# One 64-row matmul per head in attention scores and RWKV matrices, in place of one 128-row matmul on zero-masked operands

**Trace summary.** How to read it: one execution, slowest core, us unless ns; L and a number is a source line. 1 busy time by engine, 2 the same in 40 slices (tenths; PEclk the granted TensorE clock), 3 DMA queues, 4 the chain that set the end, 5 groups by cost and what they waited for, 6 DMA issues and landing times.

```text
span 2095.6 us, 25603 instructions
## 1 busy us (share of the span) xinstructions
PE 1984.0 (95%) x11064; PEld 1477.4 (71%) x11064; DVE 486.6 (23%) x1024; ACT 229.4 (11%) x485; POOL 11.6 (1%) x24
## 2 busy tenths in 40 slices
PE   6999899998999989999998899999999999999996
PEld 3776668886888877787887766666666666577653
DVE  1244344313000033455423310000111000200103
ACT  0120002101000022200310200000000000000001
POOL 0000000000000000000000000000000000000000
PEclk8999999999999999999999899999999999999999
DMA  9436453332243343201130599999999999988794
GB/s 390 177 102 241 163 204 142 127 132 121 102 180 125 155 161 123 101 21 43 54 129 1 239 420 421 421 421 421 421 421 421 421 420 421 421 327 297 265 413 169
DMA packets 73567, 510.97 MB, mean 244 GB/s; under 512 B 9202, under 2 KB 10674, under 8 KB 11892
## 3 DMA queue, kind: packets, MB, share of 16 engines
q1 hardware_dynamic: 72820, 508.76, 61.4%
q0 software_dynamic: 640, 0.66, 0.1%
HBM read 507.68 MB, written 1.70 MB: 243 GB/s over the span
## 4 chain that ended last, share of the span: by engine, by line
PE 54%; DMA 5%; DVE 2%; ACT 0%; SPq 0%; issue 0%; ACTq 0%; DVEq 0%
PE bank L583 22%; PE bank L1033 10%; PE bank L1047 7%; DMA area<-in_moe 5%; PE bank L1057 5%; PE bank L900 3%; PE bank L783 1%; PE bank L1068 1%; PE bank L781 1%; PE bank L923 1%; PE bank L1040 1%; PE bank L773 1%; DVE area L1455 1%; SPq L499 0%; PE bank L752 0%; PE bank L753 0%
## 5 line engine op out<-in xcount | busy, mean ns | idle before, releaser
L583 PE MATMUL bank<-hT,area 128*128 128x256 f32 (+1 forms) x2080 | 461.4, 382 | 8.8 <-DVE hT L1458 8.8
L583 PEld LDWEIGHTS bank<-hT,area 128*128 128x128 f32 (+1 forms) x2080 | 392.9, 190 | 72.6 <-issue 11.5
L583 PE MATMUL bank<-area,mixer 128*128 128x256 f32 (+1 forms) x1408 | 309.5, 375 | 1.0 <-ACT mixer L1407 1.0
L583 PEld LDWEIGHTS bank<-area,mixer 128*128 128x128 f32 (+1 forms) x1408 | 256.6, 188 | 51.1 <-issue 20.6
L1033 PE MATMUL bank<-area,mixer 128*64 128x256 f32 x2240 | 255.2, 381 | 5.8 <-DMA area<-in_moe 5.8
L1453 DVE TENSOR_TENSOR hT<-hT,bank 128x256 f32<-128x256 f32 x154 | 64.8, 421 | 720.5 <-ACT hT L1384 581.0
L1033 PEld LDWEIGHTS bank<-area,mixer 128*64 128x64 f32 x2240 | 161.5, 137 | 98.5 <-issue 31.3
L1047 PE MATMUL bank<-area,hT 128*128 128x512 f32 x336 | 154.1, 601 | 0.5 <-ACT hT L1414 0.5
L1057 PE MATMUL bank<-area,hT 128*64 128x512 f32 x560 | 127.7, 598 | 2.8 <-DMA area<-in_moe 2.3
L1047 PEld LDWEIGHTS bank<-area,hT 128*128 128x128 f32 x336 | 61.4, 190 | 72.4 <-issue 71.0
L596 PE MATMUL bank<-area,cS 128*32 128x256 f32 x768 | 93.3, 402 | 18.6 <-DMA area<-in_ada 18.5
(11 more groups left out here) (287 smaller groups left out, 1446.5 us busy)
## 6 DMA issues: line engine op xcount, KB each, us to landing
area<-in_moe SPq DMA_DIRECT2D x336, 1024.0 KB, 24.9
area<-in_mix SPq DMA_DIRECT2D x62, 1024.0 KB, 4.9
area<-in_ada SPq DMA_DIRECT2D x48, 1024.0 KB, 6.9
area<-in_dense SPq DMA_DIRECT2D x33, 1024.0 KB, 6.8
cst<-in_cst SPq DMA_DIRECT2D x1, 2125.5 KB, 11.6
xT<-in_xT SPq DMA_DIRECT2D x1, 1024.0 KB, 21.1
out_yT<-xT SPq DMA_DIRECT2D x4, 256.0 KB, 2.5
mixer<-in_wbB SPq DMA_DIRECT2D x2, 256.0 KB
```

The source lines that it names most:

```text
L583: last = mm(out, a, b, start=(n == 0), stop=(n == len(pairs) - 1), **kw)
```

**Old kernel.**

- time, median of 3 runs: 2096.61 us (2094.55 to 2096.95)
- time of the profiled execution: 2097.36 us
- its span in the trace: 2095.6 us
- TensorE busy (matmul): 1984.0 us, 95% of the span
- TensorE loading weights: 1477.4 us, 71%
- VectorE busy: 486.6 us, 23%
- ScalarE busy: 229.4 us, 11%
- mean granted TensorE clock: 0.985
- chain that ended last, named shares: TensorE 54%, DMA 5%, VectorE 2%

**Computes.**

```
# attention: 8 query heads, 2 key heads of 64; latents also read 128 cached keys
scores[j, g] = (q[j, g] @ k[g].T) * 64 ** -0.5
# RWKV: 4 heads of 64, both directions d, state S (value x key), per token t
S = S * w[t] - (S @ kk[t]) (kk[t] * a[t]).T + v[t] kt[t].T
y[t] = S @ r[t]
```

**Change tried.** Both operands stay unmasked, and each head becomes a matmul over its own 64 partitions, `[64 * g:64 * g + 64]` on weights and streamed data; the two heads' matmuls stand in turns, and each head writes a bank of its own. The scores go from 4 matmuls of 512 columns and 4 of 256 to 8 of 256 and 8 of 128. The matrices of one direction go from 4 of 512 columns and 4 of 128 (128 rows) to 8 of 256 and 4 of 128 (64 rows). In x and y the starting state is now the masked operand (`s0c`, both heads side by side, 128 columns wide), so that one 128-row matmul serves two heads, and y's other products, whose outputs are 64 partitions wide, go from head after head to the two heads in turns. On VectorE the masked copies of keys and of `KR` fall away, the state's copies double from 4 to 8, one 512-wide operation on `Tm` becomes two of 256, and the reads follow the new bank layout.

```diff
--- before.py
+++ after.py
@@ -209,10 +209,10 @@
         wbB, abB = cut(512), cut(512)
 
         cut = carver(wide, WIDE)
-        qL, kxL, kxP = cut(4, P), cut(2, 256), cut(2, P)
+        qL, kxL = cut(4, P), cut(256)
         pL, pP, pT = cut(8, 256), cut(8, P), cut(24, P)
         mneg, den, esink = cut(16), cut(16), cut(16)
-        atmp, krot, rtmp_k = cut(4, P), cut(P), cut(P)
+        atmp, rtmp_k = cut(4, P), cut(P)
 
         cut = carver(work, WORK)
         sigz = cut(2, 512)
@@ -221,13 +221,13 @@
         Bc, KcR = [cut(2, P) for _ in range(2)], [cut(2, P) for _ in range(2)]
 
         cut = carver(wide, WIDE)
-        KR = [cut(2, 2, 2, P) for _ in range(2)]
+        KR = [cut(2, 2, P) for _ in range(2)]
         MTQ = [cut(2, 2, 2, P) for _ in range(2)]
         AKQ = [cut(2, 2, 2, P) for _ in range(2)]
-        shared = 1024 * 6
+        shared = 1024 * 5
         Tm, TmT = [cut(4, P) for _ in range(2)], [cut(4, P) for _ in range(2)]
         Xs, nU = [cut(256) for _ in range(2)], [cut(256) for _ in range(2)]
-        s0c, ecr, elast = cut(4, 64), cut(4), cut(4)
+        s0c, ecr, elast = cut(4, 2, 64), cut(4), cut(4)
 
         P1 = [qT[:, 2 * d:2 * d + 2, :].rearrange("p a (b t) -> p (a b) t", b=2) for d in range(2)]
         cut = carver(wide, WIDE, shared)
@@ -673,9 +673,13 @@
                 project(l, ["decay_rate"])
                 pe.wait_ge(sem("attn_in"), l + 1)
                 for j in range(4):
-                    mm(bank[4 + j][:, :], qL[:, j, :], kxL[:, :, :], start=True, stop=True)
+                    for g in range(2):
+                        mm(bk(4 + 2 * g + j // 2, 2, 256)[:, j % 2, :], qL[64 * g:64 * g + 64, j, :],
+                           kxL[64 * g:64 * g + 64, :], start=True, stop=True)
                 for j in range(4):
-                    last = mm(bk(2 + j // 2, 2, 256)[:, j % 2, :], qT[:, j, 0:P], kxP[:, :, :], start=True, stop=True)
+                    for g in range(2):
+                        last = mm(bk(2 + g, 4, P)[:, j, :], qT[64 * g:64 * g + 64, j, 0:P],
+                                  kT[64 * g:64 * g + 64, 0:P], start=True, stop=True)
                 last.then_inc(sem("scores_done"), 1)
                 project(l, ["gate_gla", "br", "bk", "bv"])
                 pe.wait_ge(sem("probs_ready"), l + 1)
@@ -749,11 +753,15 @@
                     if d == 1:
                         pe.wait_ge(sem("mats_read"), 2 * (k - 1) + 1)
                     for c in range(2):
-                        mm(bank[2 + c][:, :], Bc[d][:, c, :], KR[d][:, c, :, :, :], start=True, stop=True)
-                        mm(bank[4 + c][:, :], KcR[d][:, c, :], KR[d][:, c, :, :, :], start=True, stop=True)
+                        for first, source in ((2, Bc), (4, KcR)):
+                            for i in range(2):
+                                half = slice(64 * i, 64 * i + 64)
+                                mm(bk(first + i, 2, 256)[:, c, :], source[d][half, c, :], KR[d][half, c, :, :],
+                                   start=True, stop=True)
                     for c in range(2):
                         for i in range(2):
-                            last = mm(bk(6, 4, P)[:, 2 * c + i, :], KR[d][:, c, 0, i, :], Bc[d][:, c, :],
+                            half = slice(64 * i, 64 * i + 64)
+                            last = mm(bk(6 + i, 2, P)[:, c, :], KR[d][half, c, 0, :], Bc[d][half, c, :],
                                       start=True, stop=True)
                     last.then_inc(sem("mats_done"), 1)
 
@@ -785,13 +793,14 @@
                         last.then_inc(sem(f"inv_TP{d}"), 1)
                 for d in range(2):
                     pe.wait_ge(sem(f"inv_T{d}"), k * LEVELS)
-                    for h in range(4):
-                        c, i = h // 2, h % 2
-                        out = bank[2 + d][:, 64 * h:64 * h + 64]
-                        pairs = [(AKQ[d][:, c, 0, i, :], Vn[:, st, 64 * h:64 * h + 64])]
+                    for c in range(2):
                         if st == 1:
-                            pairs.append((KR[d][:, c, 0, i, :], s0c[:, 2 * d + c, :]))
-                        last = acc(out, pairs)
+                            mm(bank[2 + d][:, P * c:P * c + P], KR[d][:, c, 0, :], s0c[:, 2 * d + c, :, :],
+                               start=True, stop=False, skip_group_check=True)
+                        for i in range(2):
+                            h = 2 * c + i
+                            last = mm(bank[2 + d][:, 64 * h:64 * h + 64], AKQ[d][:, c, 0, i, :],
+                                      Vn[:, st, 64 * h:64 * h + 64], start=(st == 0), stop=True, skip_group_check=True)
                     last.then_inc(sem("x_done"), 1)
                 for d in range(2):
                     pe.wait_ge(sem("xs_ready"), 2 * (k - 1) + d + 1)
@@ -801,15 +810,18 @@
                     last.then_inc(sem("u_done"), 1)
                 pe.wait_ge(sem("nu_ready"), 2 * k)
                 for c in range(2):
-                    for i in range(2):
-                        h = 2 * c + i
-                        pairs = []
+                    out = bk(6, 2, P)[:, c, :]
+                    if st == 1:
                         for d in range(2):
-                            pairs.append((Vn[:, st, 64 * h:64 * h + 64], AKQ[d][:, c, 1, i, :]))
-                            pairs.append((nU[d][:, 64 * h:64 * h + 64], MTQ[d][:, c, 1, i, :]))
-                            if st == 1:
-                                pairs.append((s0c[:, 2 * d + c, :], KR[d][:, c, 1, i, :]))
-                        last = acc(bk(6, 2, P)[64 * i:64 * i + 64, c, :], pairs)
+                            mm(out, s0c[:, 2 * d + c, :, :], KR[d][:, c, 1, :], start=(d == 0), stop=False,
+                               skip_group_check=True)
+                    for d in range(2):
+                        for source, weights in ((Vn[:, st, :], AKQ[d]), (nU[d], MTQ[d])):
+                            for i in range(2):
+                                h = 2 * c + i
+                                last = mm(out[64 * i:64 * i + 64], source[:, 64 * h:64 * h + 64], weights[:, c, 1, i, :],
+                                          start=(st == 0 and d == 0 and source is not nU[d]),
+                                          stop=(d == 1 and source is nU[d]), skip_group_check=True)
                 last.then_inc(sem("y_done"), 1)
                 if st == 0:
 
@@ -1287,9 +1299,9 @@
                 act.wait_ge(sem("max_ready"), l + 1)
                 for h in range(8):
                     j, g = h // 2, h % 2
-                    af(pP[:, h, :], bk(2 + j // 2, 4, P)[:, 2 * (j % 2) + g, :], ACT.Exp, bias=mneg[:, h:h + 1],
+                    af(pP[:, h, :], bk(2 + g, 4, P)[:, j, :], ACT.Exp, bias=mneg[:, h:h + 1],
                        scale=0.125, accum_out=den[:, h:h + 1])
-                    af(pL[:, h, :], bk(4 + j, 2, 256)[:, g, :], ACT.Exp, bias=mneg[:, 8 + h:9 + h],
+                    af(pL[:, h, :], bk(4 + 2 * g + j // 2, 2, 256)[:, j % 2, :], ACT.Exp, bias=mneg[:, 8 + h:9 + h],
                        scale=0.125, accum_out=den[:, 8 + h:9 + h])
                 af(esink, esink, ACT.Exp).then_inc(sem("probs_exp"), 1)
                 project(l, ["bv"])
@@ -1553,21 +1565,17 @@
                 dve.wait_ge(sem("layer_in"), 64 + 128 * (l + 1))
                 mul(atmp, bk(2, 4, P), over(C("sin"), 4))
                 mul(qL, qT[:, :, P:TOK], over(C("cos"), 4))
-                mul(krot, bank[3][:, 0:P], C("sin"))
+                mul(kxL[:, 0:P], bank[3][:, 0:P], C("sin"))
                 chained(mul(rtmp_k, kT[:, P:TOK], C("cos")))
                 add(qL, qL, atmp)
-                chained(add(krot, krot, rtmp_k))
-                hm = C("hm64")
+                v.tensor_copy(kxL[:, P:256], kcT[:, :])
+                add(kxL[:, 0:P], kxL[:, 0:P], rtmp_k).then_inc(sem("attn_in"), 1)
+                dve.wait_ge(sem("scores_done"), l + 1)
+                by_group = mneg.rearrange("p (s j g) -> p s j g", s=2, j=4)
                 for g in range(2):
-                    scaled(kxL[:, g, 0:P], krot, hm[:, g:g + 1])
-                    scaled(kxL[:, g, P:256], kcT[:, :], hm[:, g:g + 1])
-                    last = scaled(kxP[:, g, :], kT[:, 0:P], hm[:, g:g + 1])
-                last.then_inc(sem("attn_in"), 1)
-                dve.wait_ge(sem("scores_done"), l + 1)
-                for j in range(4):
-                    v.tensor_reduce(mneg[:, 8 + 2 * j:10 + 2 * j], bk(4 + j, 2, 256), AX.X, ALU.max)
-                for b in range(2):
-                    last = v.tensor_reduce(mneg[:, 4 * b:4 * b + 4], bk(2 + b, 4, P), AX.X, ALU.max)
+                    for b in range(2):
+                        v.tensor_reduce(by_group[:, 1, 2 * b:2 * b + 2, g], bk(4 + 2 * g + b, 2, 256), AX.X, ALU.max)
+                    last = v.tensor_reduce(by_group[:, 0, :, g], bk(2 + g, 4, P), AX.X, ALU.max)
                 chained(last)
                 for st in range(2):
 
```

(27 more changed lines are left out.)

**Effect.** Change in run time: -1.0%.

The change makes the kernel faster: 2074.24 us (median of 4 runs, 2072.98 to 2076.11) against 2096.2 us before (2094.55 to 2096.95), a ratio of 0.9896 with a 95% interval of 0.9884 to 0.9908, or 22 us. The span of the profiled execution is 2072.6 us against 2095.6, 23.0 us less.

The account below looks back on a forecast made before the run. The prediction took TensorE, busy 95% of the span, as the bound. Its terms, 13 + 2 + 3.5 + 7 - 1 = 24.5 us saved, gave 2072 us, between 2061 and 2088, with a 0.86 chance of faster.

Parts of the forecast that it names:

- central step: TensorE: two matmuls on separate 64-row halves run at once, as output halves do, bounded by 0.114 us per 256-column record.
- Matrices: RWKV scans: sixteen 256-column records take 1.8 us, not 3.43; 13 us saved over 8 places, some 2 more behind a wait.
- Scores: Score matmuls: 7.2 us becomes 3.6, saving 3.5 us; the prompt's scores about even.
- y: y's matmuls: 17.9 us becomes about 10 with heads in turns and 16 full records, saving 7 us.
- VectorE: Two masked products fall away ahead of the matrices; four state copies and one more PSUM read come: about 1 us lost.
- halves that don't overlap: Rival on TensorE's row halves: columns stay as many, only y's 7 us remain, time near 2090 us; no separate chance given.
- every change of half drains the array: Rival: twenty-four records per direction at full latency take about 9 us, not 4.3, 8 times; near 2130 us; slower overall 0.07.

**Why the prediction was right, and where its terms were off.**

The main cause of the 22 us is that TensorE runs two 64-row matmuls at once, one in each half of its rows. In the matrices of RWKV a pair of 256-column records on the two halves takes as long as one alone, so that the same columns pass in 1.83 us in place of 3.43, and the whole stage in 2.37 in place of about 4.4 us in 6 of 8 places (4.6 in place of 6.1 in the two that follow a wait). These matrices are 15.3 us of the 24.8 us that the stages save. It is not that 64 rows are cheaper: with the scores of the lower half all put ahead of the upper half's, the lower half's records started 0.216 us apart while it worked alone, as did 128-row records of 256 columns before. Nor is it enough to leave the zeros out: with the same 64-row matrix matmuls, all of one half ahead of the other's, the kernel took 2081.65 us, and half of the matrices' gain was gone. And it is not VectorE: with its masked products put back the kernel took 2074.68 us against 2074.24.

The forecast was 2072 us, and its central step, that row halves overlap as output halves do at 0.114 us per 256-column record, held: sixteen records in 1.83 us are 0.114 each. The Trainium skill, in TensorE: Matmul & The Clock Gate (Part 3: Packing small matmuls, and the table of Why this matters for your kernels), states both parts of this: matmuls in distinct row groups run together, and a single one of 32 rows takes as long as one of 128. The trace agrees for 64 rows, with 0.114 us a record in turns and 0.216 alone.

Term by term:

- Matrices, forecast 13 us and some 2 more behind a wait: 15.3 us, but made up differently. The 256-column products saved the 1.6 us foreseen. The 128-column products, for which no gain was counted because their number stays, went from about 0.89 to 0.54 us a block: pairs of them run side by side too, with their weight loads, and a load of 64 rows is no shorter by itself (188 ns against 192 of 128 rows). And the scans that start behind a wait saved less, not more (1.6 and 1.45 us): TensorE stands about 3.6 us there, and in the matrices behind it the granted clock is half for a time; in layer 1 the mean was 0.73 over the 6.00 us before and 0.51 over the 4.55 us after, in layer 0 0.72 over 6.19 and 0.50 over 4.57. The shorter work lies almost wholly in the slow stretch.
- Scores, forecast 3.5 us: 4.7. The latents' part saved 3.2 us, nearly as foreseen; the prompt's 128-column products, called about even, saved another 1.5 us in the same way.
- y, forecast 7 us: 3.0. This is the step that failed most. The group of 17.9 us that it started from holds 32 records (about 4.2 us) of another stage, so y had only 13.7 to lose from, and it ended at 8.3 + 2.8 = 11.1 us of busy time, where about 10 was forecast. Of the two, the mixed group is the larger miss. In the first scans 32 records took 2.50 us head after head, 0.078 each, already less than the 0.111 us of 128-column records with all 128 outputs (eight inversion records in 0.89 us), so the heads overlapped in part before; in turns they took 1.90 us, 0.059 each, close to the 0.057 forecast. In the second scans four full records of the merged state product take 0.64 us, 0.16 each rather than 0.11, as the change between full and half-array matmuls costs time here too. With the heads put back one after the other and the merged state product kept, y's first scans took 2.50 us, exactly as before the change, and its second scans 4.84 against 4.79: the gain needs the turns.
- x, left out of the sum: 1.8 us, in the second scans, where 16 fewer records of 64 columns outweigh 8 more of 128 (32 records became 24 per scan).
- VectorE, forecast 1 us lost: the wait ahead of the second scans' matrices grew from 3.6 to 3.7 us, twice. With the masked products put back it was 4.5 us each time, so they cost 0.8 us there; the added state copies must have taken about as much, though they were not tried alone.
- Not foreseen: 1.7 us lost in a projection of layer 1 that the change doesn't touch, by a granted clock of 0.80 in place of 1.00, and an estimated 1.1 us where TensorE changes between full-height and 64-row matmuls, about 0.1 us at each change.

The misses have opposite signs: y and the two unforeseen losses on one side, the 128-column products and x on the other. By luck the total, 24.5 us forecast and 22 measured, came out better than its parts. The stages' savings reach the end nearly whole: the matrices put head after head cost about 7.9 us by the stages and 7.4 us in time.

The rival of the prediction, halves that don't overlap (near 2090 us), is excluded by the 0.114 us; the one in which every change of half drains the array (near 2130 us) by the same rows, since the halves alternated at every matmul. What costs time is the change between full height and halves, about 0.1 us.

Left open: why that projection ran at half clock for some microseconds. It did so in the profiles of the changed kernel and of two of the four variants (the matrices by head and the masked products put back), and not in those of the kernel before and the other two. Whether the separate PSUM banks that the change gives the two heads are needed for the overlap wasn't tried.

**What to carry to other kernels.**

A matmul that contracts over 64 partitions leaves half of TensorE idle whether the other rows hold zeros or are left out; leave them out and put the products of two heads on opposite halves next to each other in the program, so that both the streaming and the weight loads overlap. Turns matter: with the same matmuls grouped by half, half of the matrices' gain was lost (7.9 of 15.3 us). Keep such blocks long, since each change between full-height and 64-row matmuls cost about 0.1 us here. When a saving is read from a row of a helper's line, first ask of which stages its records are.

**What the runs showed of the hardware.**

- Matmuls on different row halves do not keep the program's order of starts. With the matrices' matmuls grouped by half and sixteen 256-column records ahead of all 128-column ones, the first of the latter started at 877.07 us, ahead of three of the former. In the scores grouped by half, the upper half started about a microsecond behind the lower (81.36 and 82.33 us), when the lower was at the fifth of its eight records. The Trainium skill, in TensorE: Matmul & The Clock Gate (Part 3, What overlaps and what doesn't), has matmuls strictly in order of start and end; the starts here say otherwise.
- The weight loads of two row halves overlap: a load of 64 rows takes 188 ns and one of 128 rows 192 (medians), yet eight 64-row records of 128 columns, each with its load, took 0.54 us, eight of 128 rows 0.89.
- A change between full-height and 64-row matmuls costs about 0.1 us: ahead of a block of 64-row matmuls the starts are 0.31 us apart in place of 0.22, and the first full-height record behind it takes 0.48 us in place of 0.38.
- TensorE's granted clock fell to half without an idle time in front: from 834 to 838 us of the changed kernel, within back-to-back matmuls, it was 0.54 and 0.61 on average in two stretches of 2 us, and the projection took 1.7 us longer. TensorE had been busy without a gap from 815 us on, the last 4 us before the fall with matmuls of 512 columns, half of them with one row of weights. Two of the variants did the same work there at full clock, so what made it fall stays open.
